# An encoder layer on eight cores: where eight blocks of later weights sit in the load queue, and one more place for them

**Profile.** One profiled execution on the slowest core, in us unless ns is written; L12 is line 12 of the kernel. 1 busy time (PEld: TensorE's weight loads), 2 busy tenths in 40 slices (PEclk: granted clock), 3 DMA queues, 4 the chain that ended last, 5 costly groups with the idle time before them and its releaser, 6 DMA issues.

```text
span 962.4 us, 12034 instructions; the slowest of 8 cores (953.5 to 962.4 us)
## 1 busy us (share of the span) xinstructions
PE 813.8 (85%) x5044; PEld 513.0 (53%) x5044; DVE 325.9 (34%) x555; ACT 270.3 (28%) x459; POOL 57.5 (6%) x85
## 2 busy tenths in 40 slices
PE   1998899999999999999599888999766666666666
PEld 1778899888878887767476543333211111111111
DVE  2666766558353657345165421100000000000000
ACT  5755566355444355333233210100000000000000
POOL 0220000001100002000000200000000000000000
PEclk9998999999999999999799775999999999999999
DMA  8735676453333431217628999899999999999997
GB/s 269 216 112 158 180 214 207 148 172 111 97 109 114 133 122 45 72 45 228 206 88 277 336 342 320 269 334 347 343 323 343 345 337 325 346 345 333 336 343 284
DMA packets 40966, 223.11 MB, mean 232 GB/s; under 512 B 5467, under 2 KB 5723, under 8 KB 21201
## 3 DMA queue, kind: packets, MB, share of 16 engines
q1 hardware_dynamic: 37760, 216.55, 67.8%
q10 hardware_dynamic: 3153, 5.80, 2.5%
HBM read 221.77 MB, written 0.56 MB: 231 GB/s over the span
## 4 chain that ended last, share of the span: by engine, by line
PE 55%; DMA 34%; DVE 7%; ACT 2%; issue 1%; SPq 0%; ACTq 0%; DVEq 0%
DMA w_raw<-in_w_gate_up 14%; PE psum L609 10%; PE psum L622 10%; PE psum L610 9%; PE psum L611 9%; DMA split_raw<-in_w_down 7%; DMA tokens<-in_w_gate_up 4%; DMA split_raw<-in_w_gate_up 3%; DMA own_raw<-in_w_down 3%; DMA w_raw<-in_w_proj 2%; PE psum L881 2%; DMA tokens<-in_x 2%; PE psum L865 1%; PE psum L628 1%; PE psum L627 1%
## 5 line engine op out<-in xcount | busy, mean ns | idle before, releaser
L1339 DVE TENSOR_TENSOR w_lo<-w_raw,w_hi 128x1024 fp32r<-128x1024 f32 (+1 forms) x128 | 137.6, 1076 | 81.2 <-ACT w_hi L1029 81.2
L609 PE MATMUL psum<-x_hi,w_hi 128*128 128x512 f32 x384 | 160.8, 419 | 0.0
L610 PE MATMUL psum<-x_lo,w_hi 128*128 128x512 f32 x384 | 151.6, 395 | 0.0
L611 PE MATMUL psum<-x_hi,w_lo 128*128 128x512 f32 x384 | 151.6, 395 | 0.0
L1029 ACT ACTIVATE w_hi<-w_raw 128x1024 fp32r<-128x1024 f32 (+1 forms) x128 | 117.8, 922 | 115.7 <-PE psum L628 40.5
L1641 DVE TENSOR_TENSOR act_prod<-psum,work 128x256 f32<-128x256 f32 x11 | 4.7, 424 | 321.0 <-ACT work L1319 321.0
L609 PEld LDWEIGHTS psum<-x_hi,w_hi 128*128 128x128 f32 x384 | 73.2, 191 | 18.9 <-issue 4.4
L1314 ACT ACTIVATE work<-psum,small 128x512 f32<-128x512 f32 x11 | 7.6, 687 | 269.3 <-PE psum L622 269.3
L611 PEld LDWEIGHTS psum<-x_hi,w_lo 128*128 128x128 f32 x384 | 72.9, 190 | 16.6
L610 PEld LDWEIGHTS psum<-x_lo,w_hi 128*128 128x128 f32 x384 | 73.4, 191 | 11.4
L622 PE MATMUL psum<-big_raw,work 128*64 128x512 f32 x240 | 56.3, 600 | 23.5 <-DMA big_raw<-in_w_gate_up 23.5
(11 more groups left out here) (292 smaller groups left out, 1083.6 us busy)
## 6 DMA issues: line engine op xcount, KB each, us to landing
w_raw<-in_w_proj SPq DMA_DIRECT2D x108, 512.0 KB, 4.0
big_raw<-in_w_gate_up SPq DMA_DIRECT2D x30, 1024.0 KB, 33.0
big_raw<-in_w_down SPq DMA_DIRECT2D x18, 1024.0 KB, 33.0
tokens<-in_w_gate_up SPq DMA_DIRECT2D x16, 1024.0 KB, 32.5
split_raw<-in_w_gate_up SPq DMA_DIRECT2D x12, 1024.0 KB, 29.7
extra_raw<-in_w_gate_up SPq DMA_DIRECT2D x10, 1024.0 KB, 33.7
out_raw<-in_w_gate_up SPq DMA_DIRECT2D x9, 1024.0 KB, 34.2
big_raw<-in_w_out SPq DMA_DIRECT2D x8, 1024.0 KB, 12.2
```

The source lines that it names most:

```text
L609: mm(dst, ahi, bhi, start=first, stop=False)
L610: mm(dst, ahi, blo, start=False, stop=False)
L611: return mm(dst, alo, bhi, start=False, stop=last)
L1339: tt(w_lo[:, s], raw_unit(u), w_hi[:, s].bitcast(F32), ALU.subtract).then_inc(lo_done, 1)
```

**Old kernel.**

| what | before |
|---|---|
| median of 3 runs | 957.44 us (lowest 956.74) |
| profiled execution: its own time | 964.2 us |
| profiled execution: span of the slowest core (all cores: 953.5 to 962.4) | 962.4 us |
| TensorE matmuls busy | 813.8 us (85%) |
| VectorE, ScalarE, GpSimd busy | 325.9, 270.3, 57.5 us |
| DMA moved, mean rate | 223.11 MB, 232 GB/s |
| chain that ended last | PE 55%, DMA 34%, DVE 7% |

**Reference program.**

```python
u = rms_norm(h, norm_mix)
p = u @ w_in                                   # one projection for all heads
o_fox = forgetting_attention(...)              # 6 heads, from columns of p
o_gdn = gated_deltanet(...)                    # 6 heads, convolution, chunked delta rule, scan
o_mem = memory_attention(mq, mk, mv)           # 4 heads, mkv = rms_norm(mem) @ w_mem_kv
h = h + concat([o_fox, o_gdn, o_mem]) @ w_out
gate, up = split(rms_norm(h, norm_ffn) @ w_gate_up)     # 2 x 5632 columns
h = h + (silu(gate) * up) @ w_down
```

**Modification.** The seven early loads no longer stand in a row ahead of the last eight projection blocks: each stands behind one projection block, numbers 40, 46, 52, 60, 68, 93 and 97, and an eighth stands behind block 101. In narrow units the low half is written behind the high half in the same `w_hi` slot (512 + 512 of its 1024 columns) and no longer to `w_lo`, so `w_lo` is free once the wide units are done, and the place `split2`, which lies in it, moves from the freed places to the early ones. The order of the places changes with it; their number stays 22.

```diff
--- before.py
+++ after.py
@@ -158,8 +158,8 @@
 
 
 
-EARLY_PLACES = ["extra0", "extra1", "own0", "own1", "ring1", "spare", "own2"]
-FREED_PLACES = [*(f"big{i}" for i in range(RAW_BIG)), "ring0", "split0", "split1", "split2", "part0", "part1"]
+EARLY_PLACES = ["extra0", "extra1", "spare", "own0", "own1", "ring1", "own2", "split2"]
+FREED_PLACES = [*(f"big{i}" for i in range(RAW_BIG)), "ring0", "split0", "split1", "part0", "part1"]
 LATE_PLACES = ["part2"]
 PLACES = EARLY_PLACES + FREED_PLACES + LATE_PLACES
 
@@ -179,6 +179,8 @@
     _p = place_of(_i)
     PLACE[N_PROJ + _i] = _p, _last.get(_p, -1)
     _last[_p] = N_PROJ + _i
+EARLY_AT = [40, 46, 52, 60, 68, 93, 97, 101]
+assert len(EARLY_AT) == len(EARLY_PLACES)
 BLOCK_OF = {u: i for i, b in enumerate(BLOCKS) for u in b}
 
 CONST = {}
@@ -492,6 +494,13 @@
             at_ = n * (u - BLOCKS[b][0])
             return block_slot(b)[0][:, at_:at_ + n]
 
+        def split_slots(u):
+
+            n, s = unit_cols(u), SLOT * (u % SPL)
+            if u < N_WIDE:
+                return w_hi[:, s:s + n], w_lo[:, s:s + n]
+            return w_hi[:, s:s + n], w_hi[:, s + n:s + 2 * n]
+
         def head_visit(t):
 
             out_ = []
@@ -570,9 +579,12 @@
 
                     sp.wait_ge(sem("fox_mixed"), N_FOX)
                     sp.wait_ge(sem("conv_step"), 3 * TAPS * N_GDN)
-                if place[:-1] == "split":
+                if place in ("split0", "split1"):
 
                     sp.wait_ge(unit_done, OUT_UNIT0)
+                if place == "split2":
+
+                    sp.wait_ge(unit_done, N_WIDE)
                 if place == "part2":
 
                     sp.wait_ge(sem("gdn_mixed"), N_PAIRS)
@@ -588,8 +600,11 @@
             for t in range(TT):
                 sp.dma_start(tokens[:, t, :], x_v[:, t, :]).then_inc(sem(f"x_in{t}"), 16)
 
-            first, early = N_PROJ + len(EARLY_PLACES), N_PROJ - 8
-            for b in [*range(early), *range(N_PROJ, first), *range(early, N_PROJ), *range(first, len(BLOCKS))]:
+            for b in range(N_PROJ):
+                load(b)
+                if b in EARLY_AT:
+                    load(N_PROJ + EARLY_AT.index(b))
+            for b in range(N_PROJ + len(EARLY_PLACES), len(BLOCKS)):
                 load(b)
             for hf in range(2):
 
@@ -611,8 +626,8 @@
                 return mm(dst, alo, bhi, start=False, stop=last)
 
             def w_tiles(u, a, b):
-                s = SLOT * (u % SPL)
-                return w_hi[:, s + a:s + b], w_lo[:, s + a:s + b]
+                hi, lo = split_slots(u)
+                return hi[:, a:b], lo[:, a:b]
 
             def mm_unit(u, acc, own, first, last):
 
@@ -1025,8 +1040,7 @@
                     act.wait_ge(unit_done, u - SPL + 1)
                 b = BLOCK_OF[u]
                 act.wait_ge(block_slot(b)[1], block_at[b])
-                s = SLOT * (u % SPL)
-                fn(w_hi[:, s:s + unit_cols(u)], raw_unit(u), ACT.Copy).then_inc(hi_done, 1)
+                fn(split_slots(u)[0], raw_unit(u), ACT.Copy).then_inc(hi_done, 1)
 
             chain = [0]
             eps = K["eps"]
@@ -1335,8 +1349,8 @@
                 if u >= OUT_UNIT0:
                     return
                 dve.wait_ge(hi_done, u + 1)
-                s = slice(SLOT * (u % SPL), SLOT * (u % SPL) + unit_cols(u))
-                tt(w_lo[:, s], raw_unit(u), w_hi[:, s].bitcast(F32), ALU.subtract).then_inc(lo_done, 1)
+                hi, lo = split_slots(u)
+                tt(lo, raw_unit(u), hi.bitcast(F32), ALU.subtract).then_inc(lo_done, 1)
 
             def x_split(k):
```

**Predicted.** Bound by TensorE to the projection's end, then by DMA from the freed places' opening to the last weight. 957.4 - 12.5 - 3.1 = 941.8, with 1 us allowed for waits: 943 us predicted, 939 to 949.

**Outcome.** The edit saved 1.4% of the run time.

| what | before | after |
|---|---|---|
| median | 957.62 us | 943.62 us (943.49 to 944.0, 4 runs) |
| ratio after to before | | 0.9858, 95% interval 0.9838 to 0.9877 |
| profiled execution: its own time | 964.2 us | 943.61 us |
| TensorE matmuls busy | 813.8 us | 802.6 us |
| DMA moved, mean rate | 223.11 MB, 232 GB/s | 223.11 MB, 237 GB/s |

14.0 us less, 1.4%. The profiled execution of before was 6.8 us above the first median of its kernel (957.44 us), that of after was at its median; so the two traces show where the time went, but their difference of 20.6 us isn't the gain. Medians in this document are of all runs, of which a few fell in a slower state of the chip (one of the four of before, at 987.95 us); ratios and intervals are of the fast runs alone.

A forecast was written before the change was run, and what follows sets the result against it.

The forecast's parts named there:

- The stall and its clock: TensorE idle 9.5 us from 450 to 470 us, then 3 us at low clock: about 12.5 us come off.
- One block less in the stream: In the DMA-bound stream up to the last weight: 140 instead of 141 blocks, 3.1 us less.
- No stall from the spread blocks: In the projection: each early block, about 3.1 us of DMA time behind a projection block, causes no stall.
- The route to the slow side: Eight early blocks each delay a projection block 3.1 us: 25 against 15.6 saved, about 967 us; over 2% slower got 3%.
- Halving the slot adds no work: In the halved slot: the change adds no work, so no time was put down for it.
- The sum: Whole kernel: 957.4 - 12.5 - 3.1 = 941.8 us, plus 1 us allowed, predicted as 943 us.
- 1 us for new waits: Whole kernel: 1 us allowed for small new waits, on top of 941.8 us.

**Why the prediction was right.**

The main cause of the 14.0 us: before the change, seven loads of 1 MB stood in one queue ahead of a projection block that was wanted soon. That block landed 17.8 us after its issue instead of 3.5 us, ScalarE waited 14.5 us in front of it, TensorE was idle for 9.5 us from 450 to 470 us (8.8 us in the mean of the eight cores) and worked at 0.70 of its clock from 470 to 480 us. With the loads spread one by one there is no idle time and no lower clock there. With the spreading alone, seven early blocks and unshared slots, the kernel took 948.18 us on a chip where the kernel before took 958.4 us; with sharing and eighth block but the row kept, it took 958.31 us, no gain. The rest of the gain is put down to the eighth early block, which leaves one block less to the stream that sets the end; it wasn't tested apart from the shared slots that make room for it.

- **The stall and its clock, 12.5 us forecast.** The mechanism was right, the size some 2 us too large. On the slowest cores the freed places (those that open at the end of the projection) are first loaded at 495.01 us instead of 507.44 us, 12.4 us earlier; in the mean of the eight cores it is 495.2 instead of 506.1 us, 10.9 us. The spreading alone measured 10.2 us in the medians, 9.1 to 13.4 us by its interval (0.9860 to 0.9905). The forecast took the 12.5 us from the slowest core of an execution that was itself 6.8 us above the median. Before the change the seven blocks of the row landed in the order of their issue, from 447.1 to 466.8 us, and the projection block 1.3 us behind the last of them. The Trainium skill, DMA: Bandwidth & Descriptors (Queues, rings and completion order), says that each DMA engine takes the descriptors of a ring in order; the trace agrees with that by this order of landing.
- **One block less in the stream, 3.1 us forecast.** From 500 to 900 us the DMA engines are busy throughout (share 0.99, 339 GB/s; 1.00 and 342 GB/s from 700 to 800 us) and TensorE isn't (63.5 of 100 us from 700 to 800 us), so the end follows the number of blocks: with four early blocks instead of seven spread ones the kernel took 10.2 us longer, 3.4 us for a block. The Trainium skill, HBM Reference (Specifications (TRN2)), gives about 358 GB/s for a core when both of a pair read; the 342 GB/s here are 96% of that, so the stream has little rate to gain.
- **No stall from the spread blocks.** From 440 to 500 us the projection blocks landed in 3.4 to 3.8 us with one early block among them; from 180 to 260 us, with three early blocks among them, in 3.3 to 6.5 us (before, without any, in 3.8 to 7.1 us). The route to the slow side, each early block holding up a projection block by its 3.1 us and ending at 967 us, did not come about. It is not impossible: with the eight early loads in two rows of four, the first row cost 4 us of TensorE's time.
- **Halving the slot adds no work.** VectorE was busy for 324.8 us after and 325.9 us before, ScalarE for 270.6 and 270.3 us.
- **The sum.** 12.5 + 3.1 us less 1 us for new waits gave 943 us; 943.62 us was measured. That the sum fits this closely is in part luck: the spreading brought about 2 us less than its term, and what is left for the eighth block, 14.0 - 10.2 = 3.8 us from two sets of runs, is more than its 3.1 us. Neither difference is clear of the noise: the interval of the gain is 11.8 to 15.5 us, and the eighth block by itself (the changed kernel against its seven spread blocks with unshared slots) wasn't timed in one set of runs.

What the forecast did not see: TensorE's own lead is partly lost again before it meets the stream. In the delta rule's tail, behind stretches in which TensorE was busy for 8.09 and 7.39 of 10 us, its clock fell. Stretches of the changed kernel, slowest core (us, length, busy PE, PEld, DVE, ACT, POOL, clock, DMA share, GB/s):

```profile
520.00:530.00 10.00, 8.09 (x96) 4.10 (x92) 7.85 (x12) 3.17 (x8) 4.51 (x4) 1.00 1.01 350
530.00:540.00 10.00, 7.39 (x167) 5.43 (x168) 2.33 (x5) 1.19 (x2) 2.18 (x2) 1.00 0.98 341
540.00:560.00 20.00, 18.11 (x163) 11.04 (x160) 3.23 (x7) 2.19 (x5) 0.00 (x0) 0.51 0.99 343
```

From 540 to 560 us the granted clock is 0.51, near the lower level of 1.2 GHz, and four matmuls of the output projection take 1.90 us in the changed kernel's chain where they took 1.01 us in that of the kernel before. The last of the mixed heads is ready at 577.81 us, 4.0 us earlier than before (581.77 us) and not 12.4. It costs hardly anything: the DMA engines stay busy (share 0.99), and TensorE catches up with them only at 633 us. The eight cores show it: from 540 to 560 us four of them had a clock of 0.51 to 0.60, the other four 0.88 to 0.91, and both groups took 436.3 us in the mean from the first freed place to the first store. That is the sense in which the stream sets the end: a loss of TensorE inside it is free as long as the places keep opening.

**What to carry to other kernels.**

In a queue that issues in order, a bulk load that isn't urgent must not stand in a row in front of a small one that is: put single bulk loads right behind a small load, and check that the next small load is issued some microseconds later (7.7 us of distance behind a row of four cost nothing, 0.1 us behind another cost 4 us). Where a transfer stream sets the end, two numbers tell what a change is worth: when the stream starts, and how many blocks are left in it. Room for one more early block is worth one block's transfer time (2.8 to 3.5 us here, over three or four blocks), and only if its load doesn't make the start later: here an eighth block in the row gave back all that it brought.

**What the runs showed of the hardware.**

A row of big loads lands nearly at the rate of the steady stream: the seven blocks landed 2.8 to 3.7 us apart, where the stream has 3.1 us for a block (1.05 MB at 340 GB/s). It is slower at its start: the first of them took 8.1 us from issue to landing (a projection block had been issued 0.4 us ahead of it), and a single early block of the changed kernel 6.4 to 6.5 us. An idle time of TensorE cost more than itself here: behind 9.5 us of it the clock stood at 0.70 from 470 to 480 us, 3 us more; behind 12.3 us (the changed kernel with its eight early loads in one row) it stood at 0.50, that is 1.2 GHz, in the stretch of 10 us in which TensorE came back.
